# Squares two blocks behind the rounding, softplus behind the loop, and twenty warm-up matmuls in a decoder layer on eight cores

## The chip, the cores and the metric

The kernel runs on all 8 cores of one Trainium2 chip as one program. The time of an execution is in device microseconds, that of the slowest core. Each core computes 128 of the 1024 positions of the output; nothing is exchanged between cores.

## What is computed

One decoder layer in float32, width 1024, 1024 positions:

```python
h = _rmsnorm(x, g_mix[l])
u = h @ w_in[l]
q, k, v, og, gk_lr, xr, xg = jnp.split(u, offsets, axis=-1)
...
log_a = -LRU_C * r * jax.nn.softplus(-lam.astype(jnp.float32))
a = jnp.exp(log_a)
...
x = x + y_mix @ w_mix_out[l]
```

`_rmsnorm` divides by the root of the mean of x squared over the width. A gated linear attention and a gated linear recurrence (RG-LRU) feed `y_mix`; cross-attention over 256 memory tokens and a gated feed-forward network of width 2816 follow. What matters here is the start: x is multiplied by `g_mix`, projected, and the sum of the squares of x is needed for the norm, which is applied to the projected values behind the projection. `softplus` of `lru_lambda` is a small computation of 512 numbers.

## The kernel before

A core works on a window of 1024 positions that ends with its own 128. x lies transposed in eight blocks k of 128 channels by 1024 positions (KT = 8). Large projections run at single-pass float32r precision on TensorE and are made exact by three products: each operand is split into a rounded part (`a_hi`, `w_hi`) and the rest (`a_lo`, `w_lo`).

The engines' programs are written out by hand, one queue each, with semaphores between them. At the start:

- SP's queue (lines 466 to 486) issues the transfers: parameters, the first 256 columns of weight slots 0 and 1, blocks 1 to 7 of x with the further parts of the two slots between them, and then slots 2 and up as buffers come free. ScalarE's queue issues the two halves of block 0 (line 1143).
- GpSimd splits the first 256 columns of the two slots (lines 523 and 525), then waits for block 4's rest (line 531) and makes the identity and the masks; then it splits later slots (lines 514 and 519).
- ScalarE loads a table, makes `exp(-|lambda|)` (lines 1148 and 1150), and then for each block rounds x times g (line 1159) and squares x (line 1162), from the third block on after waiting for the sum that frees one of two buffers. Between blocks it rounds the second 256 columns of both slots (block 1) and their last 512 (block 3). Behind the loop come the core's own columns (line 1174) and, behind the low-rank code from TensorE, its copy (line 1176) and the norm's root (line 1179).
- VectorE starts the softplus series (lines 1432 to 1446), then for each block makes the rest of x times g (line 1461), the sum of squares (lines 1470 and 1475) and, in block 0, the end of softplus; in blocks 1 and 3 it also makes the rests of the weights (lines 1480 and 1487), in block 4 the code's weights times g (line 1465). Behind the loop it waits for the norm's root (line 1489).
- TensorE does `WARM_UP` float32 matmuls of 128 by 128 ones (line 646), then the first projection (line 680): 12 matmuls of 512 columns a block for two slots, where block 0 runs in two halves. Behind block 4 and behind block 7 it does the code's matmuls (line 654), then the sum over channels of the summed squares (line 696), the own projections (line 594), the spreading of the norm (line 704), and the further projections with the recurrence's gates in them (lines 604 and 641).

A TensorE matmul in full float32 shows as two records, one in float32r as one. The two places of the loop:

```python
if k >= 2:
    act.wait_ge(s_acc, k - 1)
act.activation(squares[k % 2][:, :], x[:, k, :], ACT.Square).then_inc(s_sq, 1)
...
dve.wait_ge(s_sq, k + 1)
...
dve.tensor_tensor(acc[:, :], squares[k % 2][:, :], acc[:, :], ALU.add).then_inc(s_acc, 1)
```

Of the kernel before, what the change touches and what calls it, by code (L numbers as in the profile page):

```python
# [22 lines left out]
P = 128  # L23
# [4 lines left out]
S = 1024  # L28
# [3 lines left out]
KT = D // P  # L32
# [38 lines left out]
KIB = 1024  # L71
# [23 lines left out]
WARM_UP = 9  # L95
# [98 lines left out]
def build(nc, xT, xtok, xown, memT, wstream, params, w_gk_in, w_gk, w_gates, gain_rows, marks_in, y):  # L194
    ctx = ExitStack()
    with ctx:
# [13 lines left out]
        def at(name, shape, dt, offset):  # L210
            return nc.alloc_sbuf_tensor_at(name, shape, dt, offset=offset)
# [23 lines left out]
        squares = [at(f"squares{i}", [P, S], F32, R2 + 4 * KIB * (1 + i)) for i in range(2)]  # L235
# [888 lines left out]
        def _(act):  # L1124
# [22 lines left out]
            lam = par[:, PARAMS["lru_lambda"]:PARAMS["lru_lambda"] + LRU_TILES]  # L1147
            step(act.activation(small[:, 0, :], lam, ACT.Abs))
            step.settle()
            act.activation(small[:, 1, :], small[:, 0, :], ACT.Exp, scale=-1.0).then_inc(s_sp, 1)  # L1150
            for k in range(KT):
# [8 lines left out]
                if k >= 2:  # L1160
                    act.wait_ge(s_acc, k - 1)
                act.activation(squares[k % 2][:, :], x[:, k, :], ACT.Square).then_inc(s_sq, 1)
                if k == 1:
                    act.wait_ge(s_second, 32)
                    cs = slice(FIRST_COLS, SECOND_COLS)
                    for n in range(2):
                        act.activation(w_hi[:, n, cs], raw(n)[:, cs], ACT.Identity).then_inc(s_seh, 1)
                elif k == 3:
                    cs = slice(SECOND_COLS, D)
                    for n in range(2):  # L1170
                        act.wait_ge(*loaded(n))
                        act.activation(w_hi[:, n, cs], raw(n)[:, cs], ACT.Identity).then_inc(s_hi["act"], 1)
            for k in range(KT):
                act.activation(h_own[:, k, :], x[:, k, FIRST:], ACT.Identity, scale=col("g_mix", k)).then_inc(s_hown, 1)
            act.wait_ge(s_gkp, 1)
# [242 lines left out]
        def _(dve):  # L1418
# [10 lines left out]
            sm = [small[:, n, :] for n in range(12)]  # L1429
            lam = par[:, PARAMS["lru_lambda"]:PARAMS["lru_lambda"] + LRU_TILES]  # L1430
            dve.wait_ge(s_sp, 1)
            step(dve.tensor_scalar(sm[2], sm[1], 2.0, None, ALU.add))
            step.settle()
            step(dve.reciprocal(sm[3], sm[2]))
            step.settle()
            step(dve.tensor_tensor(sm[4], sm[1], sm[3], ALU.mult))
            step.settle()
            step(dve.tensor_tensor(sm[5], sm[4], sm[4], ALU.mult))
            step.settle()
            step(dve.tensor_scalar(sm[6], sm[5], 1.0 / 17, None, ALU.mult))  # L1440
            def softplus_terms(odd):
                for d in odd:
                    step.settle()
                    step(dve.scalar_tensor_tensor(sm[6], sm[6], 1.0 / d, sm[5], ALU.add, ALU.mult))

            softplus_terms((15, 13, 11))

            def softplus_end():
                step(dve.tensor_scalar(sm[7], lam, -1.0, 0.0, ALU.mult, ALU.max))
                step.settle()  # L1450
                step(dve.scalar_tensor_tensor(sm[8], sm[6], 1.0, sm[4], ALU.add, ALU.mult))
                step.settle()
                step(dve.scalar_tensor_tensor(sm[9], sm[8], 2.0, sm[7], ALU.mult, ALU.add))
                step.settle()
                step(dve.tensor_scalar(sm[10], sm[9], 4.0, None, ALU.mult))
                dve.tensor_scalar(sm[11], sm[9], -8.0, None, ALU.mult).then_inc(s_spd, 1)

            for k in range(KT):
# [4 lines left out]
                if k == 4:  # L1463
                    dve.wait_ge(s_x[4], 32)
                    dve.tensor_tensor(gkw[:, :, :], gkw[:, :, :],
                                      par[:, PARAMS["g_mix"]:PARAMS["g_mix"] + KT].unsqueeze(2)
                                      .to_broadcast([P, KT, GK_GROUP]), ALU.mult).then_inc(s_gk, 1)
                dve.wait_ge(s_sq, k + 1)
                if k == 0:
                    dve.tensor_copy(acc[:, :], squares[0][:, :]).then_inc(s_acc, 1)  # L1470
                    softplus_terms((9, 7, 5, 3))
                    softplus_end()
                else:
                    dve.wait_ge(s_acc, k)
                    dve.tensor_tensor(acc[:, :], squares[k % 2][:, :], acc[:, :], ALU.add).then_inc(s_acc, 1)
# [6 lines left out]
                elif k == 3:  # L1482
                    cs = slice(SECOND_COLS, D)
                    dve.wait_ge(s_fs, 2)
                    for n in range(2):
                        dve.wait_ge(s_hi["act"], HI_COUNT[n])
                        dve.tensor_tensor(w_lo[:, n, cs], raw(n)[:, cs], w_hi[:, n, cs].bitcast(F32),
                                          ALU.subtract).then_inc(s_lo["dve"], 1)
            dve.wait_ge(s_std, 1)
# [439 lines left out]
```

## Time and profile before

| | us |
|---|---|
| median of 3 runs (lowest, highest) | 377.79 (377.71, 379.33) |
| the profiled execution, its time | 378.82 |
| its span, slowest core (core 4) | 377.0 |
| spans of the 8 cores | 372.3 to 377.0 |
| TensorE busy in that span | 362.9 (96%) |
| VectorE, ScalarE, GpSimd busy | 242.2, 211.3, 89.0 |

The profile has one execution. A span runs from a core's first to its last instruction; the time of the execution includes what lies around it. Durations of matmuls are modelled at their ends, so that their spacing, the difference of their starts, says more than the length of one. The granted clock is given as a share of 2.4 GHz.

### The profile page before, as it was taken

The page shows a single profiled execution, that of the slowest core. Times are in us where ns is not written, and L with a number is a line of the kernel's source. Part 1 is how long each engine was busy: PE and PEld are TensorE (multiplying, and loading weights), DVE is VectorE, ACT ScalarE, POOL GpSimd, SP SyncE. Part 2 cuts the span into 40 slices and gives each one's busy share as a digit, 9 for nine tenths or more (in the row PEclk, how much of TensorE's full clock was granted, in tenths as well). Part 3 has the DMA queues.
Part 4 walks back from the last instruction along what each step waited for, and adds up shares of the span by engine and source line. Part 5 has one row for each costly group of instructions (what it writes and reads, how often), then busy time and mean ns, then how long its engine had stood idle before and what let it go on. Part 6 is the DMA issues. An engine that isn't in the chain of part 4 may idle for free.

```text
span 377.0 us, 6215 instructions; the slowest of 8 cores (372.3 to 377.0 us)
## 1 busy us (share of the span) xinstructions
PE 362.9 (96%) x2402; PEld 313.4 (83%) x2402; DVE 242.2 (64%) x422; ACT 211.3 (56%) x343; POOL 89.0 (24%) x73
## 2 busy tenths in 40 slices
PE   4999999998999999999999999999999999999993
PEld 4767877767678899899899798899898888889982
DVE  3992398799994999623163112333579888888584
ACT  4891667789899639603014020424358676666554
POOL 2159000002110000590008676692420000000000
PEclk9699999999999999999999999999999999999998
DMA  7992550515135613850199999907999999999401
GB/s 213 285 315 80 187 206 0 169 56 173 51 106 174 223 57 112 265 186 6 52 285 313 332 343 340 339 7 254 289 320 321 314 321 339 328 337 319 150 0 56
DMA packets 22476, 77.50 MB, mean 206 GB/s; under 512 B 2672, under 2 KB 3504, under 8 KB 22320
## 3 DMA queue, kind: packets, MB, share of 16 engines
q1 hardware_dynamic: 21296, 73.70, 59.4%
q10 hardware_dynamic: 1152, 3.41, 2.9%
q8 instruction: 19, 0.31, 0.4%
q14 instruction: 9, 0.07, 0.1%
HBM read 76.58 MB, written 0.52 MB: 205 GB/s over the span
## 4 chain that ended last, share of the span: by engine, by line
PE 70%; DVE 10%; DMA 6%; ACT 6%; POOL 5%; issue 2%; SPq 0%; DVEq 0%; POOLq 0%; ACTq 0%
PE ps L594 21%; PE ps L1060 8%; PE ps L680 6%; PE ps L1097 6%; PE ps L810 6%; DMA raw_h<-wstream 4%; PE ps L604 4%; PE ps L584 4%; PE ps L959 4%; POOL w_lo L519 3%; DVE w_lo L1425 2%; DVE lru_xc L1525 2%; DMA raw_own<-wstream 2%; PE ps L641 1%; POOL w_hi L514 1%
## 5 line engine op out<-in xcount | busy, mean ns | idle before, releaser
L514 POOL TENSOR_SCALAR w_hi<-raw_own 128x1024 fp32r<-128x1024 f32 x12 | 13.9, 1162 | 112.4 <-DVE lru_ix L1548 54.2
L1425 DVE TENSOR_TENSOR w_lo<-raw_own,w_hi 128x1024 fp32r<-128x1024 f32 x27 | 32.4, 1216 | 0.7 <-ACT w_hi L1139 0.7
L1139 ACT ACTIVATE w_hi<-raw_own 128x1024 fp32r<-128x1024 f32 x23 | 23.9, 1054 | 3.4 <-PE ps L1060 2.1
L594 PEld LDWEIGHTS ps<-ht,raw_early 128*128 128x128 f32 x208 | 24.6, 190 | 0.6
L594 PE MATMUL ps<-ht,raw_early 128*128 128x130 f32 x208 | 24.9, 274 | 0.0
L604 PE MATMUL ps<-a_hi,w_hi 128*128 128x512 f32 x64 | 21.0, 409 | 0.0
L594 PEld LDWEIGHTS ps<-h_own,raw_own 128*128 128x128 f32 x160 | 18.5, 190 | 2.8 <-issue 2.8
L604 PE MATMUL ps<-a_lo,w_hi 128*128 128x512 f32 x64 | 19.9, 391 | 0.0
L604 PE MATMUL ps<-a_hi,w_lo 128*128 128x512 f32 x64 | 19.8, 390 | 0.0
L1060 PE MATMUL ps<-w_hi,ht_hi 128*128 128x512 f32 (+1 forms) x48 | 19.5, 407 | 0.0
L594 PE MATMUL ps<-h_own,raw_own 128*128 128x130 f32 x160 | 19.3, 277 | 0.0
L519 POOL TENSOR_TENSOR w_lo<-raw_own,w_hi 128x1024 fp32r<-128x1024 f32 x8 | 19.1, 2388 | 0.7
L1330 ACT ACTIVATE ht<-x,par 128x130 f32<-128x130 f32 x16 | 6.5, 403 | 22.7 <-DVE x L1746 22.7
L584 PE MATMUL ps<-m_hi,w_hi 128*128 128x256 f32 x64 | 18.6, 290 | 0.0
L1060 PE MATMUL ps<-w_hi,ht_lo 128*128 128x512 f32 (+1 forms) x48 | 18.1, 378 | 0.0
L584 PE MATMUL ps<-m_lo,w_hi 128*128 128x256 f32 x64 | 18.1, 283 | 0.0
L584 PE MATMUL ps<-m_hi,w_lo 128*128 128x256 f32 x64 | 18.1, 283 | 0.0
L1060 PE MATMUL ps<-w_lo,ht_hi 128*128 128x512 f32 (+1 forms) x48 | 17.9, 373 | 0.0
L594 PEld LDWEIGHTS ps<-ht,raw_own 128*128 128x128 f32 x144 | 17.2, 190 | 0.6
L594 PE MATMUL ps<-ht,raw_own 128*128 128x130 f32 x144 | 17.2, 274 | 0.0
L514 POOL TENSOR_SCALAR w_hi<-raw_h 128x1024 fp32r<-128x1024 f32 x7 | 7.3, 1048 | 41.8 <-DMA raw_h<-wstream 29.6
L519 POOL TENSOR_TENSOR w_lo<-raw_h,w_hi 128x1024 fp32r<-128x1024 f32 x7 | 16.8, 2394 | 0.6
(294 smaller groups left out, 1018.7 us busy)
## 6 DMA issues: line engine op xcount, KB each, us to landing
raw_own<-wstream SPq DMA_DIRECT2D x52, 512.0 KB, 7.4
raw_early<-wstream SPq DMA_DIRECT2D x28, 512.0 KB, 9.2
raw_h<-wstream SPq DMA_DIRECT2D x26, 512.0 KB, 8.9
raw_gla<-wstream SPq DMA_DIRECT2D x14, 512.0 KB, 9.6
x<-xT SPq DMA_DIRECT2D x7, 512.0 KB, 11.0
raw_own<-xtok SPq DMA_DIRECT2D x7, 512.0 KB, 4.8
raw_h<-wstream ACTq DMA_DIRECT2D x4, 512.0 KB, 7.4
mem_raw<-memT SPq DMA_DIRECT2D x1, 1024.0 KB, 6.0
```

The source lines that it names most:

```text
L514: pool.tensor_scalar(w_hi[:, i % SPLIT, :], raw(n)[:, :], 1.0, 1.0, ALU.mult, ALU.mult).then_inc(s_hi["pool"], 1)
L519: pool.tensor_tensor(w_lo[:, SPLIT_AT[n] % SPLIT, :], raw(n)[:, :], w_hi[:, SPLIT_AT[n] % SPLIT, :].bitcast(F32), ALU.subtract).then_inc(s ...
L584: mm = pe.matmul(out, w[:, SPLIT_AT[n] % SPLIT, ws], h[:, k, cols], start=first and m == 0, stop=last and m == 2)
L594: mm = pe.matmul(out, w[:, k * P:(k + 1) * P], rhs(k), start=(i == 0), stop=(i == KT - 1))
L604: mm = pe.matmul(out[:, b, :], w[:, SPLIT_AT[n] % SPLIT, ws], h[:, k, b * HALF:(b + 1) * HALF], start=(k == 0 and m == 0), stop=(k == KT - ...
L680: mm = pe.matmul(main[n][:, b, :], w[:, n, ws], h[:, k, b * HALF:(b + 1) * HALF], start=(k == 0 and m == 0), stop=(k == KT - 1 and m == 2))
L810: mm = pe.matmul(out, w[:, SPLIT_AT[n] % SPLIT, k * P:(k + 1) * P], kt[:, c, :], start=(c == 0 and k % 2 == 0 and m == 0), stop=(c == PRE ...
L959: mm = pe.matmul(ps[:, 2 * (1 - half) + mt, :], m[:, 2 * part + k, mt * P:(mt + 1) * P], w[:, SPLIT_AT[n] % SPLIT, k * HALF:(k + 1) * HALF ...
L1060: mm = pe.matmul(ps[:, UP_BANK + g % 2, 0:width], h[:, k, :], w[:, SPLIT_AT[n] % SPLIT, r * width:(r + 1) * width], start=(k == 0 and p == ...
L1097: mm = pe.matmul(ps[:, OUT_BANK + b, :], f[t % 4][:, :], w[:, SPLIT_AT[n] % SPLIT, b * HALF:(b + 1) * HALF], start=(t == 0 and p == 0), st ...
L1139: act.activation(w_hi[:, i % SPLIT, :], raw(n)[:, :], ACT.Identity).then_inc(s_hi["act"], 1)
L1425: dve.tensor_tensor(w_lo[:, i % SPLIT, :], raw(n)[:, :], w_hi[:, i % SPLIT, :].bitcast(F32), ALU.subtract).then_inc(s_lo["dve"], 1)
```

## The change

`WARM_UP` goes from 9 to 20. The buffers of squares go from two to six. In the loop over x, the square and its sum belong to the block two before the one that is rounded; the last two follow behind the loop. The small softplus computation goes behind the loop on both engines, and on VectorE the products of block 4 for the code and the rests of weights now stand ahead of the sum. The transfers stay as they are.

```diff
-WARM_UP = 9
+WARM_UP = 20
+SQUARES = 6
...
-        squares = [at(f"squares{i}", [P, S], F32, R2 + 4 * KIB * (1 + i)) for i in range(2)]
+        squares = [at(f"squares{i}", [P, S], F32, R2 + 4 * KIB * (i + (1 if i < 2 else 2))) for i in range(SQUARES)]
...
-            lam = par[:, PARAMS["lru_lambda"]:PARAMS["lru_lambda"] + LRU_TILES]
-            step(act.activation(small[:, 0, :], lam, ACT.Abs))
-            step.settle()
-            act.activation(small[:, 1, :], small[:, 0, :], ACT.Exp, scale=-1.0).then_inc(s_sp, 1)
+            def square(k):
+
+                if k >= SQUARES:
+                    act.wait_ge(s_acc, k - SQUARES + 1)
+                act.activation(squares[k % SQUARES][:, :], x[:, k, :], ACT.Square).then_inc(s_sq, 1)
+
             for k in range(KT):
...
-                if k >= 2:
-                    act.wait_ge(s_acc, k - 1)
-                act.activation(squares[k % 2][:, :], x[:, k, :], ACT.Square).then_inc(s_sq, 1)
                 if k == 1:
...
-                elif k == 3:
+                elif k >= 2:
+                    square(k - 2)
+                if k == 3:
...
+            for k in range(KT - 2, KT):
+                square(k)
             for k in range(KT):
                 act.activation(h_own[:, k, :], x[:, k, FIRST:], ACT.Identity, scale=col("g_mix", k)).then_inc(s_hown, 1)
+            lam = par[:, PARAMS["lru_lambda"]:PARAMS["lru_lambda"] + LRU_TILES]
+            step(act.activation(small[:, 0, :], lam, ACT.Abs))
+            step.settle()
+            act.activation(small[:, 1, :], small[:, 0, :], ACT.Exp, scale=-1.0).then_inc(s_sp, 1)
...
+            def add_square(k):
+
+                dve.wait_ge(s_sq, k + 1)
+                if k == 0:
+                    dve.tensor_copy(acc[:, :], squares[0][:, :]).then_inc(s_acc, 1)
+                else:
+                    dve.wait_ge(s_acc, k)
+                    dve.tensor_tensor(acc[:, :], squares[k % SQUARES][:, :], acc[:, :], ALU.add).then_inc(s_acc, 1)
 
             for k in range(KT):
...
-                dve.wait_ge(s_sq, k + 1)
-                if k == 0:
-                    dve.tensor_copy(acc[:, :], squares[0][:, :]).then_inc(s_acc, 1)
-                    softplus_terms((9, 7, 5, 3))
-                    softplus_end()
-                else:
-                    dve.wait_ge(s_acc, k)
-                    dve.tensor_tensor(acc[:, :], squares[k % 2][:, :], acc[:, :], ALU.add).then_inc(s_acc, 1)
...
+                if k >= 2:
+                    add_square(k - 2)
+            for k in range(KT - 2, KT):
+                add_square(k)
+            sm = [small[:, n, :] for n in range(12)]
...
+            for d in (15, 13, 11, 9, 7, 5, 3):
+                step.settle()
+                step(dve.scalar_tensor_tensor(sm[6], sm[6], 1.0 / d, sm[5], ALU.add, ALU.mult))
...
+            dve.tensor_scalar(sm[11], sm[9], -8.0, None, ALU.mult).then_inc(s_spd, 1)
+
             dve.wait_ge(s_std, 1)
```

## Rows read from the trace of the kernel before

**Rows 1.** The view of all cores: span and mean granted clock.

```profile
core 0: 372.3 us, clock 0.994
core 1: 376.1 us, clock 0.999
...
core 4: 377.0 us, clock 0.988
...
core 6: 376.7 us, clock 0.982
```

**Rows 2.** Chain that ended last, core 4: start us, us, what.

```profile
10.99 15.64 PE ps L680 x57
...
40.64 3.69 PE ps L594 x32
```

**Rows 3.** Windows of core 4: length, TensorE busy (records), granted clock, DMA share, GB/s.

```profile
9.00:10.00 1.00, 0.94 (x3) 0.68 1.04 366
10.00:16.00 6.00, 5.48 (x14) 0.50 0.97 249
```

**Rows 4.** Timeline of TensorE, core 4: start us, us, operation, idle and releaser.

```profile
1.09 4.21 PE L646 MATMUL ps<-ones 128*128 128x128 f32 x18 [1.09 <-POOL eps L505]
9.06 0.56 PE L680 MATMUL ps<-a_hi,w_hi 128*128 128x512 f32 x1 [3.76 <-POOL w_lo L525]
...
16.47 0.63 PE L680 MATMUL ps<-a_lo,w_hi 128*128 128x512 f32 x2
...
26.56 1.92 PE L654 MATMUL ps<-x,gkw 128*32 128x512 f32 x16
```

**Rows 5.** Timeline of VectorE, core 4.

```profile
9.48 0.89 DVE L1470 COPY acc<-squares 128x1024 f32<-128x1024 f32 x1
10.29 1.26 DVE L1444 SCALAR_TENSOR_TENSOR small<-small 128x4 f32<-128x4 f32 x4
...
12.21 1.28 DVE L1461 SCALAR_TENSOR_TENSOR a_lo<-x,par,a_hi 128x1024 fp32r<-128x1024 f32 x1
...
21.08 1.27 DVE L1461 SCALAR_TENSOR_TENSOR a_lo<-x,par,a_hi 128x1024 fp32r<-128x1024 f32 x1
...
29.72 1.25 DVE L1475 TENSOR_TENSOR acc<-squares,acc 128x1024 f32<-128x1024 f32 x1
41.56 0.20 DVE L1490 RECIPROCAL srec<-srec 128x8 f32<-128x8 f32 x1 [10.59 <-ACT srec L1179]
```

**Rows 6.** Timeline of ScalarE, core 4.

```profile
9.62 1.15 ACT L1159 ACTIVATE a_hi<-x,par 128x1024 fp32r<-128x1024 f32 x1 [0.32 <-DMA x<-xT]
...
18.54 1.15 ACT L1159 ACTIVATE a_hi<-x,par 128x1024 fp32r<-128x1024 f32 x1 [1.19 <-DMA x<-xT]
...
38.83 1.02 ACT L1176 ACTIVATE gk_lr<-ps 128x1024 f32<-128x1024 f32 x1 [9.15 <-PE ps L654]
```

**Rows 7.** Core 1: chain. Core 6: TensorE twice, clock. Core 0: TensorE twice, clock.

```profile
11.47 13.97 PE ps L680 x57
...
10.65 0.79 PE L680 MATMUL ps<-a_hi,w_hi 128*128 128x512 f32 x1 [1.05 <-POOL w_lo L525]
...
25.67 1.92 PE L654 MATMUL ps<-x,gkw 128*32 128x512 f32 x16
...
8.00:11.00 3.00, 1.95 (x4) 0.50 0.95 222
...
6.33 0.50 PE L680 MATMUL ps<-a_hi,w_hi 128*128 128x512 f32 x1 [1.03 <-POOL w_lo L525]
...
9.09 0.58 PE L680 MATMUL ps<-a_hi,w_hi 128*128 128x512 f32 x1 [1.57 <-POOL w_lo L525]
...
9.00:10.00 1.00, 0.92 (x3) 0.68 1.00 383
```

**Rows 8.** Timeline of GpSimd, core 4, then core 7.

```profile
9.90 1.04 POOL L525 TENSOR_TENSOR w_lo<-raw_own,w_hi 128x256 fp32r<-128x256 f32 x1
...
7.36 0.73 POOL L525 TENSOR_TENSOR w_lo<-raw_own,w_hi 128x256 fp32r<-128x256 f32 x1
```

More of the change, by code:

```diff
@@ L1426, in rest_weights @@
                                   w_hi[:, i % SPLIT, :].bitcast(F32), ALU.subtract).then_inc(s_lo["dve"], 1)
[L1429 to L1456, printed above, removed]
+            def add_square(k):
[5 more added lines that the diff above has]
+                    dve.tensor_tensor(acc[:, :], squares[k % SQUARES][:, :], acc[:, :], ALU.add).then_inc(s_acc, 1)
             for k in range(KT):
@@ L1462, in _ @@
                                              ALU.mult, ALU.subtract).then_inc(s_h, 1)
[L1463 to L1467, printed above, removed]
-                dve.wait_ge(s_sq, k + 1)
-                if k == 0:
-                    dve.tensor_copy(acc[:, :], squares[0][:, :]).then_inc(s_acc, 1)
-                    softplus_terms((9, 7, 5, 3))
-                    softplus_end()
-                else:
-                    dve.wait_ge(s_acc, k)
-                    dve.tensor_tensor(acc[:, :], squares[k % 2][:, :], acc[:, :], ALU.add).then_inc(s_acc, 1)
                 if k == 1:
@@ L1488, in _ @@
                                           ALU.subtract).then_inc(s_lo["dve"], 1)
+                elif k == 4:
+                    dve.wait_ge(s_x[4], 32)
+                    dve.tensor_tensor(gkw[:, :, :], gkw[:, :, :],
+                                      par[:, PARAMS["g_mix"]:PARAMS["g_mix"] + KT].unsqueeze(2)
+                                      .to_broadcast([P, KT, GK_GROUP]), ALU.mult).then_inc(s_gk, 1)
+                if k >= 2:
[3 more added lines that the diff above has]
+            sm = [small[:, n, :] for n in range(12)]
+            lam = par[:, PARAMS["lru_lambda"]:PARAMS["lru_lambda"] + LRU_TILES]
+            dve.wait_ge(s_sp, 1)
+            step(dve.tensor_scalar(sm[2], sm[1], 2.0, None, ALU.add))
+            step.settle()
+            step(dve.reciprocal(sm[3], sm[2]))
+            step.settle()
+            step(dve.tensor_tensor(sm[4], sm[1], sm[3], ALU.mult))
+            step.settle()
+            step(dve.tensor_tensor(sm[5], sm[4], sm[4], ALU.mult))
+            step.settle()
+            step(dve.tensor_scalar(sm[6], sm[5], 1.0 / 17, None, ALU.mult))
+            for d in (15, 13, 11, 9, 7, 5, 3):
+                step.settle()
+                step(dve.scalar_tensor_tensor(sm[6], sm[6], 1.0 / d, sm[5], ALU.add, ALU.mult))
+            step(dve.tensor_scalar(sm[7], lam, -1.0, 0.0, ALU.mult, ALU.max))
+            step.settle()
+            step(dve.scalar_tensor_tensor(sm[8], sm[6], 1.0, sm[4], ALU.add, ALU.mult))
+            step.settle()
+            step(dve.scalar_tensor_tensor(sm[9], sm[8], 2.0, sm[7], ALU.mult, ALU.add))
+            step.settle()
+            step(dve.tensor_scalar(sm[10], sm[9], 4.0, None, ALU.mult))
+            dve.tensor_scalar(sm[11], sm[9], -8.0, None, ALU.mult).then_inc(s_spd, 1)
             dve.wait_ge(s_std, 1)
```

## The prediction

> **What bounds the kernel now.** I read the cores first. The time is that of the slowest core, core 4, and cores 6 and 1 stand within 1 us of it, so a gain counts only if all three get it [rows 1]. The profiled execution took 378.82 us for a span of 377.0, and the median of the three runs shown is 377.79, 1.03 below it. I make the sum against 378.82 and take the difference over to 377.79.
>
> Then the chain that ended last, in order of time. In the first 50 us it runs through the two first weight slots, their transfer and GpSimd's split, and from 10.99 on TensorE alone: 57 matmuls of the first projection in 15.64 us, 0.274 each [rows 2]. The stages behind (norm, spreading, recurrence) hang on TensorE's progress, so what this stretch loses is not given back by itself.
>
> Why 0.274? The timeline of TensorE has 44 matmuls of the same form from 16.47 to 26.56, 0.229 each [rows 4]. The windows answer: the granted clock of core 4 is 0.68 in the tenth microsecond, so it falls at about 9.4, and 0.50 from 10 to 16, which is 1.2 against 2.4 GHz [rows 3]. Before that TensorE did its warm-ups, 18 records from 1.09 to 5.30, and then idled 3.76 us for GpSimd [rows 4]. The warm-up records take 0.234 us each for 128 columns, while records of 130 columns later take 3.69/32 = 0.115 [rows 2, 4]: the warm-ups themselves run at 1.2 GHz, though the windows write 1.00 before the first change on record. The reader is to see that the full clock, just won, is lost as the real work begins.
>
> Last I read VectorE and ScalarE in the same stretch. VectorE sums its last squares until 30.9 and then idles 10.59 us; ScalarE waits 1.19 us for x's fourth block, whose rounding starts at 18.54, and idles 9.15 us before 38.83 [rows 5, 6]. Neither stops TensorE in this loop, but at full clock TensorE comes earlier.
>
> **The change, part by part.**
>
> *Warm-ups, 9 to 20.* Each of the 11 new ones is two records. At the lower level all 20 would last 20 x 0.468 = 9.36 us, until 10.45. The rise lay between the warm-ups and core 4's fall; I put it near 6 us. By then 10.5 warm-ups are done, the other 9.5 run twice as fast, 2.2 us, and the last ends at 8.2. Bounds of the end: 7 and 10.45. On core 4 the first real matmul starts at 9.06, and the second slot is there only at 10.99, so even behind 10.45 the three matmuls of the first half block (0.69 us at full clock) end by 11.2. Cost: 0 to 0.2 us; I take 0, since 8.2 lies before 9.06. The cover is GpSimd's split, which is late on just the slow cores.
>
> *The clock.* If TensorE keeps 2.4 GHz through the two short waits, the 57 matmuls take 57 x 0.229 = 13.07 us. Core 4: 15.64 - 13.07 = 2.57 saved. Core 1 took 13.97: 0.90 saved, so it was slow only until about 13.3. Core 6 took 25.67 - 10.65 = 15.02: 1.95 saved [rows 7]. Bounds: 0 if the clock is lost as before, these if it is kept.
>
> *GpSimd beside VectorE.* On core 4 VectorE's copy of the first squares (from 9.48, 0.89 us) was under way when GpSimd's last subtraction began, and that took 1.04 us; on core 7 it took 0.73 [rows 5, 8]. The copy moves behind block 2, near 14 us. So the second slot is ready 0.31 us earlier on core 4; the bounds are 0 and 0.31, and I take 0.31 for core 1 too, whose copy I expect beside it in the same way, but not for core 6, whose transfers are spread otherwise.
>
> *The order in the loop.* ScalarE loses two small softplus instructions at the start; squares 0 and 1 run behind the rounding of blocks 2 and 3. VectorE loses 17 small steps ahead of block 1, so block 1's rest starts when its rounded part ends, at 10.8, not 12.21. With 1.27 us for a rest, 1.25 for a sum, and a weight subtraction by its share of 1024 columns: rest of block 1 until 12.0, two 256-column subtractions until 12.7, rest of block 2 until 14.0, copy until 14.9, rest of block 3 until 16.2, two 512-column subtractions, held up a little by ScalarE's rounding, until 17.6, a sum until 18.9. Then block 4's transfer rules: rounded from 18.54 to 19.69, its rest until 20.9 [rows 5, 6]. A TensorE that starts at 10.68 and takes 12 x 0.229 = 2.75 us a block reaches block 4 at 10.68 + 9 x 0.229 + 3 x 2.75 = 21.0 and wants the rest four matmuls later, at 21.9: 1.0 to spare. In the old order that rest ended at 22.3 [rows 5], which would have cost 0.4. So the order by itself is worth nothing; it keeps the clock's gain. Blocks 5 to 7 want two VectorE operations each, 2.4 us, under 2.75. No DMA is moved. SP's later waits (on the rests and the last code matmul) end earlier, and GpSimd's masks, which wait for block 4's rest, start 1.4 us earlier, on no path.
>
> *Sums later.* Squares lag by two, and with six buffers square 6 waits for sum 0, long done; what is queued behind that wait on ScalarE, square 7 and the small products, feels nothing. VectorE ends its sums near 32, against 30.9. TensorE asks for them behind the code matmuls, at 38.8 [rows 6] less the gain, 35.9: 3.9 us of cover. Cost 0.
>
> *Softplus behind the loop.* 17 small steps on VectorE. Four of them took 1.26 us with their waits, a single small operation 0.20 [rows 5]: 3.4 to 5.3 us; I take 3.7, since most of the others are single ones. It starts at 32 and ends at 35.7; behind it in the queue stands the norm's reciprocal, 41.56 before, 38.7 now. Cover 3 us; past that, each microsecond would delay the norm on every core. Cost 0. ScalarE's two instructions find most of 9 us of idleness. The result is first used behind the gates of the recurrence, past 50 us.
>
> **Sum.** Core 4: 377.0 - 2.57 - 0.31 = 374.1. Core 6: 376.7 - 1.95 = 374.7. Core 1: 376.1 - 0.90 - 0.31 = 374.9, now the slowest. The span goes from 377.0 to 374.9, by 2.1 us: its execution from 378.8 to 376.7, and the median from 377.8 to 375.7.
>
> **Rivals.**
> A. *The clock is lost again behind the warm-ups.* On core 0 it fell at about 9.4 although TensorE had done three matmuls from 6.33 on, between idle 1.03 and 1.57 us [rows 7]. On core 6, where it was low already at 8 and all the way to 11 [rows 7], the changed kernel ends its warm-ups near 7.5 and has three matmuls until 10.65: the same picture. It would run at 1.2 GHz as before and save some 0.3: span 376.4, median 377.2. Against it: the changed core 4 has only 2.5 us with three matmuls in them. The page "TensorE: Matmul & The Clock Gate" of the Trainium skill, section "HAM oscillation — how this bites in real kernels", holds that it takes a long unbroken idle gap to lose the full clock, longer than any left here. By that rule A has no place; core 0's rows speak against it.
> B. *Supply.* TensorE at full clock waits for VectorE's rest of block 4 or for its transfer. For it: 1.0 us of slack, counted on one core. Against it: behind block 4 VectorE is faster than TensorE. It would cost 0.5 to 1 of the 2.1: median 376.4.
> C. *Slower.* The clock falls not behind the warm-ups but in core 1's dense work at about 13, because the now fast TensorE waits for the second slot and for rests, and stays low for 6.8 us, as it did on core 4 from 9.4 to about 16.2 [rows 3]. That costs 3.4 us against the forecast: span 378.3, median 379.1, 1.3 slower than before. It decides once core 1 idles as much there as core 0 did from 5.3 to 9; by my times it does not.
> D. *The gain is lost downstream.* From the second slot's first matmul to the end core 1, which loses least to the clock, takes 376.1 - 11.47 = 364.6 us, core 0 only 372.3 - 9.09 = 363.2 [rows 1, 7]: something behind costs the late cores more, and the transfers are shared by all. If cores that come closer together wait that much more, 1 to 1.5 us go: median 377.0.
>
> **How the numbers follow.** Forecast 0.5, A 0.22, B 0.13, C 0.05, D 0.1. A measurement can tell about 0.5%, 1.9 us, from no change: the line is 375.9. The forecast lies 0.2 inside it, so about 0.1 of its chance falls to "same"; mild forms of B and D bring 0.05 back. Slower by over 0.5% is C in a longer form, 0.03. That gives 0.45, 0.52, 0.03. Range: below, all slow cores at core 4's 374.1, a median of 374.9, and a little for GpSimd elsewhere, 374.5; above, A at 377.2 with its spread, 377.5. C and half a tenth on either side stay out.
>
> **What would show it.** Right: 40 warm-up records ending near 8.2; no 0.50 in the windows from 9 to 16; 0.23 us a matmul from the second slot on; VectorE's rest of block 4 before TensorE wants it; the small steps between 32 and 36 with idleness behind. Wrong: 0.50 past 9 us on a slow core (A, C), TensorE idle before blocks 4 to 7 (B), or gates of the recurrence that start earlier with the same end (D).

## The result and the profile after

The changed kernel takes 377.63 us, the median of 22 runs, against 378.64 for the kernel before, 22 runs too: so 1.0 us less. The ratio is 0.9963, 95% interval 0.9951 to 0.9975; it puts the gain at 1.4 us, 0.9 to 1.9. Either is less than the 0.5% that the prediction set as its line. Ratios and intervals in this text are of executions in which neither die ran at the lower clock; on the second, third and fourth chip of the experiments one die did so in every execution, of the kernel before too, so that there only kernels of one group are compared, without a ratio. The forecast was 375.7 from 377.8. The three runs shown ahead of the prediction had a median 0.85 us below that of all 22; what is to be explained is that the gain was 1.0 (1.4 by the ratio) and not 2.1.

The profiled execution took 377.72 us, 1.10 less than before, and its span 376.0, 1.0 less. The view of all cores of the changed kernel:

```profile
core 0: 375.0 us, clock 0.991
core 1: 371.0 us, clock 0.998
core 2: 371.5 us, clock 0.998
core 3: 375.5 us, clock 0.995
core 4: 370.6 us, clock 0.995
core 5: 374.5 us, clock 0.996
core 6: 372.1 us, clock 0.999
core 7: 376.0 us, clock 0.991
```

The slow cores were 4, 6, 3 and 1, and cores 4 and 1 now stand at 370.6 and 371.0. Others have taken their place, core 7 first, which was at 372.4. The mean of the eight went from 374.6 to 373.3. Which core is last changes from one execution to the next: of 21 timed ones of the changed kernel (the 22nd took 430.11), core 7 was last in six, cores 1 and 5 in five each, core 4 in none.

Read the slowest core first. The chain of core 7, then TensorE's timeline on it, then one of its windows (length, TensorE, weight loads, VectorE, ScalarE, GpSimd, clock, DMA share, GB/s):

```profile
10.17 14.86 PE ps L681 x57
```

```profile
1.09 6.07 PE L647 MATMUL ps<-ones 128*128 128x128 f32 x40 [1.09 <-POOL eps L506]
8.68 0.50 PE L681 MATMUL ps<-a_hi,w_hi 128*128 128x512 f32 x1 [1.52 <-POOL w_lo L526]
...
10.17 0.50 PE L681 MATMUL ps<-a_hi,w_hi 128*128 128x512 f32 x1 [0.52 <-POOL w_lo L526]
...
11.58 0.63 PE L681 MATMUL ps<-a_hi,w_lo 128*128 128x512 f32 x1
12.00 0.63 PE L681 MATMUL ps<-a_lo,w_hi 128*128 128x512 f32 x1
```

```profile
10.00:15.00 5.00, 4.83 (x14) 3.84 (x15) 3.49 (x5) 3.23 (x5) 0.12 (x1) 0.66 1.01 348
```

The 57 matmuls took 14.86 us: from 11.2 to about 14 they stand 0.43 us apart. The records of the clock have it at 0.50 from 10.76 to 14.17. Core 7 is the only one on which it fell. Before, it was low there on all eight cores: on six it fell by the records, and on cores 1 and 7 it had not risen yet, their matmuls being 0.43 us apart until about 13. Core 3 shows the forecast itself, in its chain:

```profile
10.99 13.21 PE ps L681 x57
```

Behind the first projection stand the gates. On core 4 before and core 7 after:

```profile
52.99 1.13 PE L641 MATMUL ps<-lru_xc,bd 64*128 64x512 f32 x4 [0.60 <-DVE lru_xc L1525]
```

```profile
51.38 1.13 PE L642 MATMUL ps<-lru_xc,bd 64*128 64x512 f32 x4 [0.60 <-DVE lru_xc L1533]
```

They start at 51.68 us in the mean of the eight cores before and at 49.99 after, 1.69 earlier; on the later core of each pair (0, 1), (2, 3), (4, 5), (6, 7) at 52.56 before and 50.63 after, 1.93 earlier. But these four later cores end at 376.45 before and 375.25 after, only 1.2 earlier. So most of the forecast arrives at the gates, and 0.7 us of it is gone by the end.

**The supply of block 4.** Core 0, TensorE, then VectorE:

```profile
20.98 0.61 PE L681 MATMUL ps<-a_hi,w_lo 128*128 128x512 f32 x2
21.73 0.73 PE L681 MATMUL ps<-a_lo,w_hi 128*128 128x512 f32 x2
```

```profile
19.26 1.22 DVE L1444 TENSOR_TENSOR acc<-squares,acc 128x1024 f32<-128x1024 f32 x1
20.40 1.28 DVE L1449 SCALAR_TENSOR_TENSOR a_lo<-x,par,a_hi 128x1024 fp32r<-128x1024 f32 x1
```

Two matmuls stand 0.45 apart elsewhere, here 0.75: TensorE waits 0.3 us for block 4's rest, which ends at 21.7 and not at 20.9. From the second slot's first matmul to the code's first, cores 0 to 6 take 13.84, 13.74, 13.14, 13.14, 13.76, 13.71 and 13.15 us (before: 14.77, 13.90, 14.75, 15.14, 15.57, 15.28, 15.02): 13.1 where the supply holds, 0.6 to 0.7 more on the other four. Core 7, with its fall of the clock, takes 14.79.

**Softplus.** Core 7, VectorE, then GpSimd:

```profile
33.92 1.41 DVE L1487 SCALAR_TENSOR_TENSOR small<-small 128x4 f32<-128x4 f32 x7
...
35.45 1.03 DVE L1490 SCALAR_TENSOR_TENSOR small<-small 128x4 f32<-128x4 f32 x1
36.51 0.16 DVE L1492 SCALAR_TENSOR_TENSOR small<-small 128x4 f32<-128x4 f32 x1
36.70 2.22 DVE L1494 TENSOR_SCALAR small<-small 128x4 f32<-128x4 f32 x1
...
39.96 0.20 DVE L1498 RECIPROCAL srec<-srec 128x8 f32<-128x8 f32 x1 [0.97 <-ACT srec L1187]
```

```profile
35.42 1.04 POOL L515 TENSOR_SCALAR w_hi<-raw_own 128x1024 fp32r<-128x1024 f32 x1
36.55 2.35 POOL L520 TENSOR_TENSOR w_lo<-raw_own,w_hi 128x1024 fp32r<-128x1024 f32 x1
```

The steps run from 32.56 to 39.0, 6.4 us where 3.7 were put. Two operations of 0.16 us last 1.03 and 2.22, each until a GpSimd operation beside it ends. The page "SBUF — State Buffer" of the Trainium skill, section "🔬 SBUF: two separate sides", says that VectorE and GpSimd share a port pair, which one of them holds for a whole instruction while the other blocks, if the VectorE operation runs in a 2-port mode or has two inputs in SBUF. These two operations agree; the seven steps ahead of them were not held beside GpSimd's mask operations of 33.94 to 35.33, 0.20 us each. It cost nothing: 0.97 us of idleness is left ahead of the reciprocal, not 3.

**The value slots.** About 120 us in, each core's ScalarE issues the transfers of the four value slots. On the later core of each pair TensorE then waits for them. The wait on core 4 before, then the waits on core 7 after:

```profile
127.41 2.76 PE L594 MATMUL ps<-h_own,raw_h 128*128 128x130 f32 x20 [0.74 <-DMA raw_h<-wstream]
```

```profile
125.68 2.06 PE L595 MATMUL ps<-h_own,raw_h 128*128 128x130 f32 x16 [0.61 <-DMA raw_h<-wstream]
128.11 5.64 PE L595 MATMUL ps<-h_own,raw_h 128*128 128x130 f32 x48 [0.37 <-DMA raw_h<-wstream]
```

Cores 4 (early) and 5 (late) of the changed kernel, issues and windows, each in its own time:

```profile
raw_h<-wstream ACTq DMA_DIRECT2D x4, 512.0 KB, 5.1
...
120.00:121.00 1.00, 1.00 (x11) 1.00 (x10) 1.00 (x1) 1.00 (x1) 0.00 (x0) 1.00 1.05 414
...
122.00:123.00 1.00, 1.00 (x11) 1.00 (x11) 1.00 (x1) 0.59 (x2) 0.00 (x0) 1.00 0.96 389
123.00:124.00 1.00, 1.00 (x12) 1.00 (x11) 0.95 (x4) 0.00 (x0) 0.00 (x0) 1.00 1.02 418
```

```profile
raw_h<-wstream ACTq DMA_DIRECT2D x4, 512.0 KB, 7.0
...
122.00:123.00 1.00, 1.00 (x10) 1.00 (x9) 1.00 (x2) 0.99 (x2) 0.00 (x0) 1.00 0.91 283
...
124.00:125.00 1.00, 0.12 (x2) 0.00 (x0) 1.00 (x1) 0.34 (x2) 0.00 (x0) 1.00 0.95 315
125.00:126.00 1.00, 0.81 (x7) 0.81 (x8) 0.95 (x4) 0.00 (x0) 0.00 (x0) 1.00 1.02 414
```

The early core moves some 400 GB/s until 124; the late one gets 283 to 340 until 125, and then 414. That both count from the same moment is assumed; by it the early core is done at about 124.4. On core 5 TensorE does almost nothing from 124 to 125. The first of the four slots lands 3.2 to 3.3 us behind its issue on the early core of each pair and 5.1 to 5.6 on the late one. From the gates to the first key products the early core of each pair takes 93.7 us in both kernels; the late core takes longer by 1.20, 0.67, 1.32 and 1.03 before, and by 1.24, 1.09, 1.35 and 1.48 after. I call this the late core's loss. The page "HBM Reference" of the Trainium skill, section "Specifications (TRN2)", says that two cores share a memory domain of about 716 GB/s and get about 358 each when both stream. The two cores' rows from 122 to 124 add up to 672 and 758, near that sum; the halves are not near 358, as the split was uneven.

**A late fall of the clock.** Core 0, a window; the clock is 0.50 although TensorE has no idle time:

```profile
184.00:187.00 3.00, 3.00 (x12) 2.62 (x12) 0.00 (x0) 0.24 (x1) 0.00 (x0) 0.50 0.38 90
```

### The profile page after: what moved, and what is told of

It is laid out like the page before. It is cut to its first block, busy times and chain, and to the rows that moved or that the text cites. A ratio compares the mean times of both kernels' runs of the same rounds, so it can differ in the third digit from the quotient of the medians.

```text
span 376.0 us, 6260 instructions; the slowest of 8 cores (370.6 to 376.0 us)
## 1 busy us (share of the span) xinstructions
PE 363.8 (97%) x2424; PEld 314.7 (84%) x2424; DVE 246.8 (66%) x422; ACT 211.0 (56%) x343; POOL 89.8 (24%) x73
## 4 chain that ended last, share of the span: by engine, by line
PE 69%; DVE 10%; DMA 7%; ACT 6%; POOL 4%; issue 2%; SPq 0%; DVEq 0%; POOLq 0%; ACTq 0%
PE ps L595 20%; PE ps L1061 8%; PE ps L681 6%; PE ps L1098 6%; PE ps L811 6%; DMA raw_h<-wstream 5%; PE ps L605 4%; PE ps L585 4%; PE ps L960 4%; POOL w_lo L520 3%; DVE w_lo L1433 2%; DVE lru_xc L1533 2%; DMA raw_own<-wstream 2%; PE ps L642 1%; POOL w_hi L515 1%
## 5 line engine op out<-in xcount | busy, mean ns | idle before, releaser
L1449 DVE SCALAR_TENSOR_TENSOR a_lo<-x,par,a_hi 128x1024 fp32r<-128x1024 f32 (+1 forms) x9 | 10.7, 1187 | 10.7 <-ACT a_hi L1159 7.9
```

## The experiments

Each ran beside the kernel before on its own chip. On these chips the trace shows the granted clock at 0.81 over long stretches, in the kernel before as well, so that times stand near 400 us and are compared within a group alone. The page "TensorE: Matmul & The Clock Gate" of the Trainium skill, section "Seeing it yourself", names such a level, 13/16, for a die with three or more dense cores. The level agrees; on the chip of the result above, with the same eight cores at work, no trace shows it. Beside the median I give the mean of the eight spans, less that of the kernel before, with its standard error: it is steadier than the slowest core. Executions over 2.5% above the median of their kernel (at most two of each) are left out of the mean. The stretch from the second slot's first matmul to the code's is called the loop; cores 6 and 7 have 0.81 within it or right behind it in these traces, so it is given for cores 0 to 5. A fall is one to 0.50 ahead of 16 us.

### One part alone (first chip; before 404.93)

The warm-ups alone, on the kernel before:

```diff
-WARM_UP = 9
+WARM_UP = 20
```

> The kernel before with 20 warm-ups instead of 9 and nothing else. My theory (the clock is the gain, the order of the loop only keeps it): the first code matmuls start 0.4 us later than in the changed kernel, as VectorE's old order has block 4's rest at about 22.3 us, and GpSimd's last subtraction is held up by the copy (0.3 us); the time is 0.996 to 0.999 of before. Rival (the order earns the gain): no change, 0.999 to 1.001. Per core, no low clock between 9 and 16 us on at least six of eight cores in both.

Measured 404.42, ratio 0.9993 (0.9974 to 1.0012); mean -1.12 +- 0.21. No fall on any core. The loop took 13.46 to 13.48 us on four of six cores and 14.42 and 14.66 on the others.

The changed order alone:

```diff
-WARM_UP = 20
+WARM_UP = 9
```

> The changed kernel with 9 warm-ups: the order, the six buffers and the late softplus alone. My theory: at the low clock TensorE is the slowest of the three engines in the first stretch, so the time is that of before, 0.999 to 1.001, with 0.5 in the granted clock from about 9.4 on as before. Rival: the order brings 1 us (0.997).

Measured 405.02, ratio 0.9983 (0.9959 to 1.0007); mean -0.43 +- 0.21. The clock fell on six cores, between 7.5 and 8.3; on the other two it had not risen before 10.5 and 13.1. The window from 7 to 10 us of core 0, with the warm-ups alone and then with the order alone:

```profile
7.00:10.00 3.00, 2.27 (x15) 1.60 (x13) 1.22 (x3) 2.08 (x3) 2.11 (x4) 1.00 0.97 258
```

```profile
7.00:10.00 3.00, 2.47 (x7) 1.70 (x8) 0.78 (x1) 0.72 (x1) 1.28 (x2) 0.71 1.05 324
```

The order does not keep the clock; the warm-ups do.

More warm-ups, and the changed kernel itself:

```diff
-WARM_UP = 20
+WARM_UP = 28
```

> The changed kernel with 28 warm-ups, which end near 10 us instead of 8.2. If part of the forecast gain is missing because the clock falls again behind the warm-ups on some cores (rival A), no core falls now, and the slowest core is 0.5 to 1 us faster than in the changed kernel. If the loss is downstream (D) or in the supply (B), it is the same within 0.3 us, or slower by up to 0.3 since the first half block starts later.

> The changed kernel itself, so that the three others are compared on the same chip and a second profile of it is there. 0.995 to 0.998 of before. Theory D: in each pair of cores (0 and 1, 2 and 3, 4 and 5, 6 and 7) the one that starts its gates later loses another 1 to 1.5 us until the first value projections are done. Rival: which core loses has nothing to do with its neighbour.

With 28: 403.43, ratio 0.9963 (0.9944 to 0.9981), mean -1.05 +- 0.18, no fall, the loop 13.03 to 13.15 us on five of six cores. With 20: 403.90, ratio 0.9976 (0.9953 to 0.9999), mean -1.59 +- 0.18, one fall, on core 5 from 11.2 to 14.6, whose loop took 14.57. The fall of core 7 above thus returns on another core, at 1.65 us over 13.14 there and 1.43 here. Eight more warm-ups remove it, but the first real matmul comes at 9.4 us and not at 8.8 in the mean of cores 0 to 5, and the mean span is 0.54 +- 0.21 longer, though the median is 0.5 lower. Against the changed kernel the warm-ups alone lack 0.47 +- 0.24 us in the mean span, and their loop takes 13.83 us in the mean of six cores against 13.49: the full old order costs something, if little. The losses of the late cores behind the gates are 1.97, 0.87, 0.79 and, on the pair 6 and 7 with its lower clock, none; 1 to 1.5 was expected on each.

### The price of warm-ups and the supply (second chip; before 404.75)

> The changed kernel with 28 warm-ups, again, in the hope of a chip whose clock is not held down for most of the kernel, as it was for the first four. If rival A takes part of the gain, no core has a low clock between 9 and 16 us and the time is 0.993 to 0.996 of before, against 0.9963 of the changed kernel. If not, 0.996 to 0.997.

> The changed kernel with 44 warm-ups, which end near 13.7 us: a known delay of TensorE of about 3 us on the slow cores and 4 to 5 on the early ones, at full clock. If a microsecond at the start is worth one at the end, the span of the slowest core rises by 2.5 to 3.5 us over the run with 28. If the cores of a pair disturb each other more when they stand closer together (theory D), the later one loses 1.3 to 1.6 us until its first value projections, since here all start within a microsecond, and both may lose. Rival: the early core of each pair stays at 93.7 us from gates to key products whatever the distance.

28 warm-ups: 404.12, mean -0.78 +- 0.28. 44: 406.47, mean +2.03 +- 0.28. In the trace, the gates moved from 50.01 to 53.24, by 3.23 (mean of cores 0 to 5), while the mean of all spans moved by 2.8 +- 0.3. So what TensorE loses before the gates reaches the end to some 87%, give or take 10: the start is the path. Cores 2 and 3 had the full clock up to the key products: the early one took 93.70 us from the gates, the late one 2.17 more, at a distance of 0.87 us. The chain of core 1 with 44:

```profile
1.09 11.61 PE ps L647 x88
12.70 13.64 PE ps L681 x60
```

60 matmuls follow at 0.227 each without a wait, 13.01 to 13.04 us for 57 on all six cores: fed late enough, TensorE loses nothing to the supply.

> 20 warm-ups with the old order, again. The clock holds as in the changed kernel, but TensorE waits for the rests of blocks 2 to 4: 0.3 to 1.5 us more for blocks 1 to 4 than in the changed kernel. So 0.997 to 0.999 of before. Rival (the order is worth nothing): 0.996 like the changed kernel.

The same edit as the first experiment, to repeat it: 403.10, mean -1.02 +- 0.24, no fall, the loop 13.46 to 14.43, 14.05 in the mean. Both times the warm-ups alone bring 1.0 to 1.1 us.

```diff
-                elif k >= 2:
+                    square(0)
+                    square(1)
+                elif k >= 4:
                     square(k - 2)
```

with VectorE's sums moved alike, and 24 warm-ups:

> 24 warm-ups, squares 0 and 1 in ScalarE's and VectorE's idle time before block 2 arrives, and no square between the roundings of blocks 2, 3 and 4; the other sums two blocks behind as in the changed kernel. If the missing gain is supply (B), blocks 1 to 4 take 11.0 us on every core instead of 11.5 and the slowest core gains 0.3 to 0.6 us on the changed kernel: 0.994 to 0.996 of before. If supply is without weight, 0.996.

Measured 403.75, mean -0.93 +- 0.27; the loop 13.77, 13.52, 13.76, 13.15, 13.63, 13.25. ScalarE on core 0 shows why the loss stayed:

```profile
18.11 1.15 ACT L1162 ACTIVATE a_hi<-x,par 128x1024 fp32r<-128x1024 f32 x1 [2.12 <-DMA x<-xT]
```

With the squares out of the way ScalarE waits 2.12 us, and the wait is for block 4 itself.

### Each half of the changed order undone (third chip; before 404.54)

Softplus back at the start:

```diff
+            dve.wait_ge(s_sp, 1)
+            step(dve.tensor_scalar(sm[2], sm[1], 2.0, None, ALU.add))
...
+                if k == 0:
+                    terms((9, 7, 5, 3))
```

> The changed kernel with the softplus steps back at the start, around block 0. Theory (their place is worth nothing, and what they cost depends on GpSimd): at the start the 17 VectorE steps take 2.5 to 4 us together, since most of them run while GpSimd does not; behind the loop they took 6.4 us. The rest of block 1 comes 1.2 to 1.5 us later than in the control, which TensorE feels by 0.3 us at most on the cores that start early; time from the second slot's first matmul to the code's first matmul 13.1 to 14.1 us; mean of the eight spans within 0.4 us of the control. Rival (softplus behind the loop costs the norm): VectorE no longer runs up to the norm's reciprocal, and the mean span is 0.5 to 1 us shorter than the control's.

Measured 402.79 against 402.39 for the control below; mean 0.14 +- 0.25 above it. VectorE on core 2:

```profile
7.56 1.14 DVE L1452 SCALAR_TENSOR_TENSOR small<-small 128x4 f32<-128x4 f32 x3
...
10.43 0.74 DVE L1452 SCALAR_TENSOR_TENSOR small<-small 128x4 f32<-128x4 f32 x4
```

Four steps take 0.74 us, and three take 1.14 beside GpSimd's first subtraction; all 17 together some 3.7 us. Where they stand decides what they cost VectorE, not what the kernel takes.

Each square and sum in its own block:

```diff
             for k in range(KT):
...
+                add_square(k)
...
-                if k >= 2:
-                    add_square(k - 2)
```

ScalarE's squares go back alike.

> The changed kernel, softplus behind the loop, but each square and its sum in their own block. Theory: VectorE has a sum more ahead of block 4's rest, which then ends about 1 us later than in the control (21.4 to 22.3 us), TensorE waits for it 0.4 to 1.2 us longer, the time from the second slot's first matmul to the code's first matmul is 13.9 to 14.9 us on most cores against 13.1 to 13.8, and the mean of the eight spans is 0.3 to 0.9 us longer than the control's. Rival (block 4's own transfer rules, not the order): the same as the control within 0.2 us, in that stretch and in the mean.

> The changed kernel once more, the control of this group. Theory: mean of the eight spans 1.0 to 1.6 us below the kernel before, the slowest core 0.8 to 1.4 us below; at most one core loses the clock between 9 and 16 us. Rival (the gain seen so far is of one chip): less than 0.5 us in the mean.

Without the lag: 403.09, control 402.39; mean 0.52 +- 0.33 above it, which its error does not tell from nothing. The control's mean is 2.08 +- 0.37 below the kernel before, with no fall. The loop took 13.53 us in the mean of six cores without the lag and 13.76 with it, so the stretch that the lag was to protect got no longer. VectorE on core 3, without the lag, then the control:

```profile
18.22 1.29 DVE L1460 TENSOR_TENSOR w_lo<-raw_own,w_hi 128x512 fp32r<-128x512 f32 x2
19.77 1.28 DVE L1446 SCALAR_TENSOR_TENSOR a_lo<-x,par,a_hi 128x1024 fp32r<-128x1024 f32 x1 [0.26 <-ACT a_hi L1162]
```

```profile
17.60 1.22 DVE L1444 TENSOR_TENSOR acc<-squares,acc 128x1024 f32<-128x1024 f32 x1
18.80 1.29 DVE L1449 SCALAR_TENSOR_TENSOR a_lo<-x,par,a_hi 128x1024 fp32r<-128x1024 f32 x1
```

Block 4's rest begins 1 us later there, but on core 0 it begins at 19.80 without the lag and 20.10 with it, since block 4's arrival sets it. My expectation fell: the lag is not what feeds TensorE. Why the mean may be 0.5 higher all the same stays open. The lag is only a part of the order, though. The order alone (-0.43 +- 0.21), what the warm-ups alone lack on the changed kernel (0.47 +- 0.24) and this 0.52 all point to some 0.5 us for the order, none of them by much more than twice its error.

```diff
-WARM_UP = 20
+WARM_UP = 24
```

> The changed kernel with 24 warm-ups. Theory: they end at 8.1 to 9.3 us, no core loses the clock between 9 and 16 us, the second slot's first matmul is at most 0.2 us later than in the control, and the mean of the eight spans is within 0.3 us of the control, the slowest core 0 to 0.4 us shorter, since one core in eight no longer loses 1.3 us. Rival (the warm-ups push the first real matmuls and each 0.23 us of them counts): 4 x 0.23 = 0.9 us longer in the mean.

Measured 403.12; mean 0.27 +- 0.31 above the control. No fall here, but a further kernel with 24 had one (below), so 24 are no guard.

### The value slots (fourth chip, before 410.84; fifth, before 403.19)

The transfers issued ahead of a table load and a logarithm of ScalarE, on the changed kernel and on the kernel before:

```diff
+            act.wait_ge(s_big, len(BIG))
+            for n in (SLOT["v", h] for h in range(GLA_HEADS)):
+                act.dma_start(raw(n)[:, :], wstream[W_ROW[n], :, :]).then_inc(s_raw[RAW_OF[n][0]], 16)
             act.activation(gk_a[:, :, :], gk_a[:, :, :], ACT.Ln, bias=1.0).then_inc(s_lse, 1)
```

> The changed kernel with the transfers of the four value slots issued 1.3 us earlier in ScalarE's queue, ahead of a table load and a logarithm instead of behind them. Theory (part of the gain at the start is taken back because the later core of each pair waits for these slots, which its partner's transfers slow down): on the cores whose clock is full from the gates to the key products, the early core's time over that stretch stays at 93.7 us and the late core's falls from 94.7-95.3 to 93.7-94.2; the mean of the eight spans is 0.4 to 0.8 us below the same kernel with its transfers as they were (h3_again, by the difference to the kernel before of each group), the slowest core 0.5 to 1.2 us. Rival (the late core loses this time elsewhere in the stretch, and the wait is only where it shows): the late core keeps its loss of 1 us and more.

> The kernel before with the same earlier issue. Theory (the pair effect was there before the change and takes about the same from both kernels, somewhat less from this one): the late core's stretch from gates to key products falls to 93.7-94.2 us, and the mean of the eight spans is 0.3 to 0.6 us below the kernel before. Rival (the kernel before had no such loss worth naming, the change made it): less than 0.2 us in the mean.

On the changed kernel 410.48, mean -1.24 +- 0.23; on the kernel before 409.83, mean +0.26 +- 0.32. On cores 0 to 3, where this chip granted the full clock until about 125 us and 0.81 behind it on all four alike, the late core's loss was 0.59 and 0.59 in the first and 0.00 and 0.44 in the second. The wait shrank, and the kernel before gained nothing. Nor does the changed kernel show a gain: 1.24 is less than the 1.59 and 2.08 that it had without this edit on the first and third chip, where 0.4 to 0.8 more was expected.

Slots 2 and 3 asked for later:

```diff
-            for n in (SLOT["v", h] for h in range(GLA_HEADS)):
+            for n in (SLOT["v", h] for h in range(2)):
...
+                if j == 0:
+                    for n in (SLOT["v", h] for h in range(2, GLA_HEADS)):
```

> The changed kernel with the transfers of value slots 2 and 3 issued about 4 us behind those of slots 0 and 1, so that the early core asks for half as much while its late partner's first slots are under way. Theory (the late core's slots are slowed by its partner's): the late core's first two slots land 1 to 2 us sooner after their issue, its wait for them shrinks to 0 to 0.5 us, and its stretch from gates to key products to 93.7-94.5. Rival (each core's slots are slow for a reason of its own, such as four issues at once): the early core's landings get faster too, and the late core keeps 1 us of loss or more.

Measured 408.96, mean -1.44 +- 0.22; the late core's loss stayed at 0.76 and 1.30 on cores 0 to 3. Half the demand is little help: late and early core asked for their first two slots only 0.77 and 0.29 us apart, and the first still took 4.6 and 4.8 us to land on the late core, 3.4 and 3.3 on the early one.

> The changed kernel with 24 warm-ups and the earlier issue of the value slots, a candidate that should beat both kernels. Theory: no core loses the clock between 9 and 16 us, and the late cores lose at most 0.5 us in the stretch of the value slots, so the slowest core is 1.5 to 2.5 us below the kernel before, and the mean 1.6 to 2.4. Rival (what these two cost is taken by another wait further on): no more than the changed kernel itself, 0.8 to 1.4 for the slowest.

Measured 410.35, mean -0.92 +- 0.19: no better than with 20 warm-ups (-1.24), and not the 1.6 to 2.4 that I expected. Core 4 lost the clock from 10.98 to 14.39 in spite of 24 warm-ups, which on it ended at 8.16; it was idle for 1.09 us before the first real matmul and for 0.66 before the second slot.

The earlier issue once more, now with the changed kernel beside it:

> The changed kernel with the value slots issued 1.3 us earlier, once more, now beside the changed kernel itself. Theory (the wait it takes away is worth its length on the late cores): late cores lose 0 to 0.6 us from gates to key products against 1 to 1.7 in the control, and the mean of the eight spans is 0.3 to 0.6 us below the control's. Rival (the loss only moves on): the late core's loss there is halved, and the means agree within 0.2 us.

> The changed kernel itself, control of the run before it. Theory: mean of the eight spans 1.0 to 1.8 us below the kernel before, late cores lose 1 to 1.7 us from gates to key products. Rival: none of its own.

Earlier issue: median of all executions 401.66, ratio 0.9945 (0.9908 to 0.9981), mean -2.00 +- 0.25, late core's loss 0.65, 0.54, 0.48, 0.40. Control: 402.00, ratio 0.9953 (0.9920 to 0.9987), mean -1.83 +- 0.26, loss 0.96, 1.33, 0.91, 0.65. The loss falls by 0.45 in the mean of four pairs, the spans by 0.17 +- 0.20. Half the cores have no such loss, so 0.45 is worth 0.22 in the mean, which my expectation forgot. And part of it moves on. ScalarE and then VectorE of core 2 with the earlier issue:

```profile
118.33 2.80 ACTq L1266 DMA_DIRECT2D raw_h<-wstream  x4
121.16 1.28 ACT L1267 ACT_TABLE_LOAD   x1 [2.96 <-issue]
```

```profile
124.40 2.29 DVE L1598 SCALAR_TENSOR_TENSOR gk_b<-gk_b,gk_a 128x2048 f32<-128x2048 f32 x1 [1.58 <-ACT gk_a L1267]
```

In the control the four issues take 2.9 us too, but begin beside a logarithm of 1.92 us. Ahead of it they hold ScalarE's queue, and VectorE's next step waits 1.58 us where the control's began at 122.89. No version was shown to beat the changed kernel.

## Why the prediction was wrong, point by point

**Warm-ups: right on the slow cores.** The 40 records end between 7.16 and 8.47 us by core, 8.2 was forecast, bounds 7 and 10.45. On cores 0, 1 and 4 the first real matmul follows the last warm-up without idleness, at 8.32, 7.30 and 7.47; on core 4 that slot's part was split by 6.83, so there the warm-ups do hold up the first matmul, though not the second slot's, which starts at 8.52 and was split by 8.46.

**The clock: right on seven cores, and rival A on the eighth, which was the slowest.** Kept, it gives 13.14 us for 57 matmuls where the supply holds (forecast 13.07). Core 7 lost it at 10.76, idle for 1.52 us and then 0.52 around three matmuls, and took 14.79 to the code's first. I gave A 0.22 as an event for all slow cores at once. It comes one core at a time: in the profiles of the ten experiments with 20 warm-ups it came on three cores of 80. The sum put every slow core at 13.07, but there are eight chances for a fall in each execution, and a core that falls is pushed towards the last place. What it costs the kernel is less than what it costs the core: without its 1.65 us core 7 would have ended near 374.4, by my estimate, and core 3 at 375.5 would have been last, 0.5 us sooner. The page "TensorE: Matmul & The Clock Gate" of the Trainium skill, section "HAM oscillation — how this bites in real kernels", puts the loss of the full clock down to a long unbroken gap; core 7 lost it with gaps of 1.52 and 0.52 us.

**GpSimd's 0.31 us: right on five cores, missed on three.** Before, the last subtraction took 1.04 to 1.27 us on seven cores. With the warm-ups alone it took 1.04 to 1.20 on all eight. In the changed kernel it takes 0.72 to 0.73 on cores 0, 3, 4, 5 and 6, as on core 4:

```profile
7.73 0.73 POOL L526 TENSOR_TENSOR w_lo<-raw_own,w_hi 128x256 fp32r<-128x256 f32 x1
```

On cores 1, 2 and 7 it takes 1.03 to 1.04. On core 7 the copy did move, to 14.67, but the subtraction, from 9.08, ran beside block 0's second rest of VectorE (8.60 to 9.53), which the prediction left out. The second slot came 0.45 us earlier in the mean of the eight cores (10.36 to 9.91), the first real matmul 0.33 later (8.08 to 8.41).

**The order: its slack was mis-sized, rival B in part.** I had block 4's rest end at 20.9, with 1.0 us to spare on core 4. On four of the seven cores that kept the clock TensorE waited, 0.6 to 0.7 us in all over the loop. That the lag keeps the gain is not shown: undone, the loop is no longer (13.53 against 13.76). With the full old order and 20 warm-ups it takes 13.83 against 13.49 on the first chip, in one profile each (the second with a fall in it); on other chips it takes 14.05, and the changed kernel 13.76 and 13.90.

**Sums: right.** They end at 32.6 on core 7, 32 was forecast. **Softplus: mis-sized, its cover just enough.** It took 6.4 us, over the upper bound of 5.3, because GpSimd's operations held two of the steps; 0.97 us of idleness was left ahead of the reciprocal.

**The sum: this is the step that failed.** It took each slow core's remainder behind the loop as fixed, and the order of cores too. Of 2.1 us, core 4 before against core 7 after: the gates start at 52.99 and 51.38, so 1.61 arrive there, 0.5 short: core 7's loop takes 14.79 with its fall of the clock, and its second slot comes at 10.17, 0.8 sooner than core 4's did. From the gates to the end it is 324.0 and then 324.6, 0.6 more: rival D, to which I gave 0.1.

What the 0.6 is made of: the late core's loss went from 1.06 to 1.29 in the mean of four pairs; core 4 before took 94.97 us from the gates to the key products and core 7 after 95.22, 0.25 more. The waits for GpSimd's split of later slots, near 210 us, went from what core 4 had, 0.56, to 1.10 on core 7, and that is the larger part of the 0.6. The late fall of the clock, which core 6 alone had before, came on cores 0 and 3, not on core 7.

The runs show the pair's loss as a wait for transfers: with the earlier issue it fell from 0.96 to 0.52 in the mean of the fifth chip's pairs. They do not show why it grew by 0.23; in the other profiles of the changed kernel it goes from none to 1.97. The distance of the two cores may be it, but that is not shown: over all profiles with the issue left as it was, TensorE of the late core waits 0.41 to 0.63 us in the five pairs that issue 2.5 to 3.4 us apart, and 0.87 in the mean of the 24 that issue 0.9 to 1.9 apart. In the pair of cores 2 and 3 the distance fell from 2.9 to 1.0, and the loss rose from 0.67 to 1.09; but the pair of cores 6 and 7 lost 0.45 more with a distance of 1.7 and then 1.3. Why the later slots come later is open.

A and D were both named, with 377.2 and 377.0 alone. What I had not done was let mild forms of A, B and D happen together: 0.5 at the start and 0.6 behind it give 1.0 left of 2.1. The range, cut at 377.5 and hung on a median of three runs that lay 0.85 low, fell short of 377.63 for both reasons.

## What to carry to other kernels

Where the time is the slowest of eight cores, a gain counts by what the slowest keeps: ask with what chance each core loses it again, since one core of eight is enough, and do not assume that the same core stays last. A gain at the start can bring the cores of a pair closer together at the transfers that they share; read the windows of both before counting a late core's remainder as fixed. Hang a forecast of half a per cent on the spread of the runs, not on a median of three.

## What the runs showed of the hardware

- Two cores of a pair that started equal transfers 1.75 us apart did not share evenly: 389 to 418 GB/s for the first, 283 to 340 for the second (cores 4 and 5 of the changed kernel).
- A VectorE step of 0.16 us lasted 2.22 beside one GpSimd subtraction of 2.35 (core 7 of the changed kernel).
- The clock fell from 2.4 to 1.2 GHz again in a stretch without idle time, behind small matmuls (64x129, 128x128 and 64x1, from 179.86 to 183.5 on core 0 of the changed kernel), on one or two cores of eight in 12 of 20 profiles, between 182 and 192 us. On core 0 it lasts from 183.76 to 187.17 and costs 1.67 us: the stretch around it takes 23.43 us there and 21.76 on the cores without a fall.
- Four transfer issues of 512 KB take 1.8 us of ScalarE's queue on the early core of each pair in the changed kernel and 2.9 to 3.0 on the late one. Ahead of a logarithm instead of beside it they left VectorE waiting 1.58 us (core 2 of the earlier issue).
